# Retention gates of four heads as two folded pairs, and the first mixing pair begun inside the last head

### Which function is being tuned?

```
(gq, gk, gv, gg, glr_f, glr_b, rq, rk, rv, rg, m_gla, m_ret) = split_columns(h @ w_in)
...
o_gla = rmsnorm(o_f + flip(o_b), gla_norm) * jax.nn.silu(heads(gg, GLA_HEADS))
...
o_ret = head_groupnorm(r_f + flip(r_b)) * jax.nn.silu(heads(rg, RET_HEADS))
...
y = jax.nn.sigmoid(m_gla) * (o_gla @ w_branch_gla) + jax.nn.sigmoid(m_ret) * (o_ret @ w_branch_ret)
```

### What was edited?

The plain gate products of heads 4 to 7 (four tiles) become two folded pairs, `ga2` (heads 4 and 5) and `ga3` (heads 6 and 7). Each odd head from head 3 on does the first four block products of a pair between its scores and its values, and the head behind it the last three; head 7 does the first four of `mg0`, whose last three come after its values. VectorE's weight differences and sums, and ScalarE's copies and silus, are spread over the same heads. The folded token rows are made after head 2 and not after head 3. The modulation tiles are placed behind other tiles of the stream, and the sums of `mg0` come between the two sets of row scalings. The rest of the program is as it was.

```diff
-ADA_BEHIND = {"gk": 1, "gv0": 2, "gv1": 2, "rk": 2, "rv0": 2, "rv1": 2, "rq": 1, "gate": (0, 1, 1, 1, 1, 0, 0, 0)}
+ADA_BEHIND = {"gk": 1, "gv0": 2, "gv1": 2, "rk": 2, "rv0": 2, "rv1": 2, "rq": 1, "gate": (0, 0, 1, 0), "ga2": 2, "ga3": 0, "mg0": 1}
...
-    for i in range(7):
-        if i + 1 < HEADS:
-            sums.append(f"fac{i + 1}")
+    for i in range(HEADS - 1):
+        sums.append(f"fac{i + 1}")
         tile(f"gate{i + 1}")
         ada(ADA_BEHIND["gate"][i + 1])
-    pair("mg0")
+    for name in ("ga2", "ga3", "mg0"):
+        pair(name)
+        ada(ADA_BEHIND[name])
...
+            def part_copied(name, n, parts, firsts):
...
+            def gate_copied(p, n):
+                if p > 2 and n < 2:
+                    act.wait_ge(act_step, gate_at[2 * p - 2 + n])
+                part_copied(f"ga{p}", n, [parts_g], [parts_g[:, 3, :]])
+            def gate_silus(p, odd):
+                act.wait_ge(sum_taken, NO[f"ga{p}.3"] + 1)
+                act.wait_ge(values_taken, 2 * p - 1 + odd)
+                for j in range(NT):
+                    act.activation(gate[odd][:, j, :], parts_g[:, ((3, 0), (2, 1))[odd][j], :], ACT.Silu).then_inc(act_step, 1)
+                    gate_at[2 * p + odd] = step.one()
             decays(0)
             copy("gate0", gate[0], func=ACT.Silu)
-            for i in range(8):
-                if i + 1 < 4:
-                    decays(i + 1)
-                elif i < 7:
-                    turned(i + 1)
-                if i < 7:
-                    if i >= 1:
-                        act.wait_ge(values_taken, i)
-                    copy(f"gate{i + 1}", gate[(i + 1) % 2], func=ACT.Silu)
-                else:
-                    preload(ACT.Sqrt)
-                    act.wait_ge(head_var, 1)
-                    act.activation(hr[:, :], hv[:, :], ACT.Sqrt).then_inc(head_root, 1)
+            for i in range(HEADS - 1):
+                decays(i + 1)
+                if i >= 1:
+                    act.wait_ge(values_taken, i)
+                copy(f"gate{i + 1}", gate[(i + 1) % 2], func=ACT.Silu)
+            for p in range(2, 4):
+                turned(2 * p)
+                for n in range(3):
+                    gate_copied(p, n)
+                turned(2 * p + 1)
+                gate_silus(p, 0)
+                gate_silus(p, 1)
+            for n in range(3):
+                if n == 2:
+                    act.wait_ge(act_step, gate_at[7])
+                part_copied("mg0", n, [parts_m], [sig[0][:, 0, 0:256]])
+            preload(ACT.Sqrt)
+            act.wait_ge(head_var, 1)
+            act.activation(hr[:, :], hv[:, :], ACT.Sqrt).then_inc(head_root, 1)
...
+            def folded_begun(name, w0, w1, acts, features=False):
+                at, part, fold = folded_at(name)
+                assert at == done.n
+                for _ in range(4):
+                    done.one()
+                product = product_of(at, acts, features)
                 product(2, lambda h, f, k: h[:, k, 0:128], w0[:, 0:4, :], True).then_inc(part_ready, 1)
...
+            def folded_second(name, w0, w1, acts, features=False):
+                at, part, fold = folded_at(name)
+                product = product_of(at, acts, features)
                 pe.wait_ge(rows_folded, FOLDED_ROWS[name])
                 product(0, lambda h, f, k: f[:, 3, k, :], w1[:, 4:8, :], True).then_inc(part_ready, 1)
                 pe.wait_ge(part_taken, part + 1)
                 product(2, lambda h, f, k: h[:, 4 + k, 0:128], w0[:, 4:8, :], False).then_inc(part_ready, 1)
...
+            def folded_fourth(name, w0, w1, acts, features=False):
+                at, part, fold = folded_at(name)
+                product = product_of(at, acts, features)
                 pe.wait_ge(part_taken, part + 2)
                 pe.wait_ge(weights_folded, fold + 1)
                 product(0, lambda h, f, k: f[:, 0, k, :], w0[:, 0:4, :], False).then_inc(sum_ready, 1)
...
+            def folded_ended(name, w0, w1, acts, features=False):
+                at, part, fold = folded_at(name)
+                product = product_of(at, acts, features)
                 pe.wait_ge(weights_folded, fold + 3)
                 product(1, lambda h, f, k: f[:, 1, k, :], w1[:, 4:8, :], True).then_inc(sum_ready, 1)
                 pe.wait_ge(part_taken, part + 3)
                 product(2, lambda h, f, k: f[:, 2, k, :], w1[:, 0:4, :], True).then_inc(sum_ready, 1)
                 pe.wait_ge(weights_folded, fold + 4)
                 product(3, lambda h, f, k: h[:, 4 + k, 128:256], w0[:, 4:8, :], True).then_inc(sum_ready, 1)
...
+                heads_in = [(hl, folds_h)]
                 if i + 1 < HEADS:
                     before_factors(i + 1)
-                if i < 7:
                     token_rows(f"gate{i + 1}", tile(), hl)
                     pool_tiles(ADA_BEHIND["gate"][i + 1])
+                elif i % 2 == 1:
+                    name = f"ga{(i + 1) // 2}" if i < 7 else "mg0"
+                    w = tile(), tile()
+                    pool_tiles(ADA_BEHIND[name])
+                    folded_begun(name, *w, heads_in)
+                    folded_second(name, *w, heads_in)
+                    folded_fourth(name, *w, heads_in)
+                else:
+                    folded_ended(name, *w, heads_in)
                 pe.wait_ge(scores_taken, i + 1)
...
-            folded("mg0", tile(), tile(), [(hl, folds_h)])
+            folded_ended("mg0", *w, heads_in)
...
+            def weights_first(name, w0, w1):
                 at, part, fold = folded_at(name)
-                b11, b21, b12, b22 = w0[:, 0:4, :], w0[:, 4:8, :], w1[:, 0:4, :], w1[:, 4:8, :]
+                b11, b12, b22 = w0[:, 0:4, :], w1[:, 0:4, :], w1[:, 4:8, :]
                 dve.wait_ge(part_ready, part + 1)
                 dve.tensor_tensor(b11, b12, b11, ALU.subtract).then_inc(weights_folded, 1)
                 dve.tensor_tensor(b12, b22, b12, ALU.subtract).then_inc(weights_folded, 1)
+            def weights_third(name, w0, w1):
+                at, part, fold = folded_at(name)
+                b11, b22 = w0[:, 0:4, :], w1[:, 4:8, :]
                 dve.wait_ge(part_ready, part + 2)
                 dve.wait_ge(weights_folded, fold + 2)
                 dve.tensor_tensor(b22, b22, b11, ALU.subtract).then_inc(weights_folded, 1)
+            def weights_fourth(name, w0, w1):
+                at, part, fold = folded_at(name)
+                b21, b22 = w0[:, 4:8, :], w1[:, 4:8, :]
                 dve.wait_ge(part_ready, part + 3)
                 dve.wait_ge(weights_folded, fold + 3)
                 dve.tensor_tensor(b21, b22, b21, ALU.subtract).then_inc(weights_folded, 1)
...
+            def gates_summed(name):
+                at, part, fold = folded_at(name)
+                p, b = parts_g, part_banks(at, 0)
+                dve.wait_ge(sum_taken, at)
+                dve.wait_ge(sum_ready, at + 1)
+                dve.wait_ge(part_taken, part + 2)
+                S(dve.tensor_tensor(p[:, 1, :], b[0], p[:, 1, :], ALU.subtract))
+                step.one()
+                dve.wait_ge(sum_ready, at + 2)
+                S(dve.tensor_tensor(p[:, 2, :], b[1], p[:, 0, :], ALU.add))
+                step.one()
+                settle()
+                dve.wait_ge(sum_ready, at + 3)
+                S(dve.tensor_tensor(p[:, 0, :], b[2], p[:, 2, :], ALU.add))
+                step.one()
+                settle()
+                dve.tensor_tensor(p[:, 2, :], b[0], p[:, 2, :], ALU.add).then_inc(sum_taken, 1)
+                dve.tensor_tensor(p[:, 1, :], p[:, 1, :], p[:, 0, :], ALU.add).then_inc(sum_taken, 2)
+                dve.wait_ge(sum_ready, at + 4)
+                dve.tensor_tensor(p[:, 0, :], p[:, 0, :], b[3], ALU.subtract).then_inc(sum_taken, 1)
...
-                elif i < 7:
+                else:
                     decayed(i)
+                if i >= HEADS - 1 and i % 2 == 1:
+                    name = f"ga{(i + 1) // 2}" if i < 7 else "mg0"
+                    w = ring_tiles(PAIR_AT[name])
+                    weights_first(name, *w)
                 if i + 1 < HEADS:
                     gla_factors(i + 1)
                 elif i < 7:
                     ret_factors(i + 1)
+                if i >= HEADS and i % 2 == 0:
+                    gates_summed(name)
+                elif i >= HEADS - 1:
+                    weights_third(name, *w)
                 dve.wait_ge(values, i + 1)
-                dve.wait_ge(sum_taken, NO[f"gate{i}"] + 1)
+                if i < HEADS:
+                    dve.wait_ge(sum_taken, NO[f"gate{i}"] + 1)
+                else:
+                    dve.wait_ge(act_step, gate_at[i])
...
-                        if i == 6:
-                            decayed(7)
                     else:
                         last.then_inc(values_taken, 1)
-                if i == 3:
+                if i == 2:
                     rows_fold(hl, folds_h, ((0, 4),))
```

(59 more changed lines are left out.)

### What did one profiled run look like?

One profiled execution on the slowest core, in us unless ns is written; L12 is line 12 of the kernel. 1 busy time (PEld: TensorE's weight loads), 2 busy tenths in 40 slices (PEclk: granted clock), 3 DMA queues, 4 the chain that ended last, 5 costly groups with the idle time before them and its releaser, 6 DMA issues.

```text
span 1127.0 us, 16975 instructions
## 1 busy us (share of the span) xinstructions
PE 1088.3 (97%) x6746; PEld 825.4 (73%) x6760; DVE 634.0 (56%) x1274; ACT 311.5 (28%) x719; POOL 223.7 (20%) x307
## 2 busy tenths in 40 slices
PE   7999999999999999999999998999898999999998
PEld 6789888898887888885555554478667859997443
DVE  1355345433666676544666666438876436767456
ACT  4370010026432312151111110253584332221000
POOL 0065597850690030000000000020031000000000
PEclk9999999999999999999999999999989999999999
DMA  9942333472256445578999999934301423445441
GB/s 381 425 185 113 149 150 149 154 305 75 75 187 264 183 152 195 201 294 315 425 425 426 424 425 425 409 124 165 136 1 60 165 75 129 171 149 205 169 149 38
DMA packets 35297, 243.69 MB, mean 216 GB/s; under 512 B 4000, under 2 KB 4256, under 8 KB 6544
## 3 DMA queue, kind: packets, MB, share of 16 engines
q1 hardware_dynamic: 33776, 236.29, 53.7%
q0 software_dynamic: 864, 4.16, 1.0%
q10 hardware_dynamic: 576, 2.11, 0.5%
HBM read 240.45 MB, written 2.10 MB: 215 GB/s over the span
## 4 chain that ended last, share of the span: by engine, by line
PE 83%; DVE 5%; DMA 4%; ACT 4%; issue 2%; SPq 1%; ACTq 0%; DVEq 0%
PE bank L1507 21%; PE bank L1504 11%; PE bank L1920 9%; PE bank L2279 9%; PE bank L1484 7%; DMA arena<-in_stream 4%; PE bank L1950 4%; PE bank L1555 4%; PE bank L1475 2%; PE bank L1871 1%; PE bank L1880 1%; PE bank L1714 1%; PE bank L2256 1%; PE bank L1766 1%; PE bank L1769 1%
## 5 line engine op out<-in xcount | busy, mean ns | idle before, releaser
L1507 PE MATMUL bank<-ring,arena 128*128 128x256 f32 x784 | 174.5, 380 | 1.8 <-ACT arena L1332 0.7
L1507 PEld LDWEIGHTS bank<-ring,arena 128*128 128x128 f32 x784 | 147.9, 190 | 22.8 <-ACT arena L1332 1.0
L744 POOL TENSOR_SCALAR ring<-ring,sc,consts 128x256 f32<-128x256 f32 x128 | 96.1, 765 | 96.5 <-DMA ring<-in_stream 50.5
L931 ACT ACTIVATE arena<-bank 128x256 f32<-128x256 f32 x90 | 32.5, 381 | 190.8 <-PE bank L1507 155.3
L1484 PE MATMUL bank<-ring,arena 128*128 128x256 f32 x320 | 71.0, 380 | 0.9 <-DMA ring<-in_stream 0.9
L1484 PEld LDWEIGHTS bank<-ring,arena 128*128 128x128 f32 x320 | 60.3, 190 | 10.2 <-DMA ring<-in_stream 1.4
L1504 PE MATMUL bank<-arena,ring 128*128 128x128 f32 x528 | 63.0, 275 | 0.0
L1504 PEld LDWEIGHTS bank<-arena,ring 128*128 128x128 f32 x528 | 61.7, 192 | 0.5
L1920 PE MATMUL bank<-ring,arena 128*64 128x256 f32 x512 | 57.2, 381 | 0.9 <-DMA ring<-in_stream 0.9
L1484 PE MATMUL bank<-ring,hTl 128*128 128x256 f32 x256 | 56.6, 379 | 0.0
L1920 PEld LDWEIGHTS bank<-ring,arena 128*64 128x64 f32 x512 | 36.4, 137 | 24.8 <-issue 8.0
(11 more groups left out here) (544 smaller groups left out, 2026.0 us busy)
## 6 DMA issues: line engine op xcount, KB each, us to landing
ring<-in_stream SPq DMA_DIRECT2D x163, 1024.0 KB, 7.3
arena<-in_stream SPq DMA_DIRECT2D x38, 1024.0 KB, 15.1
hTc<-in_stream SPq DMA_DIRECT2D x9, 1024.0 KB, 13.6
hTl<-in_stream SPq DMA_DIRECT2D x8, 1024.0 KB, 12.6
consts<-in_consts ACTq DMA_DIRECT2D x1, 1344.0 KB, 10.9
arena<-in_mem SPq DMA_DIRECT2D x2, 512.0 KB, 4.4
arena<-in_x SPq DMA_DIRECT2D x1, 1024.0 KB, 18.3
arena<-in_ctx SPq DMA_DIRECT2D x1, 1024.0 KB, 23.5
```

What stands on the lines that cost most here:

```text
L744: pool.tensor_scalar(wk, wk, scv[:, k, 0:1], ones[:, 0:1], ALU.mult, ALU.mult).then_inc(ada_step, 1)
L931: ins = act.activation((p[:, 0, :], p[:, 1, :], first)[n], b, ACT.Copy)
L1507: mm = pe.matmul(b, lhs(*source, k), rhs[:, k, :], start=(start and k == 0), stop=(k == 3), skip_group_check=True)
```

### What were the times without the change?

| what | us |
|---|---|
| median of three runs (lowest, highest) | 1130.09 (1129.86, 1132.26) |
| the profiled execution's own time | 1129.11 |
| its span in the profile | 1127.0 |
| TensorE matmul busy | 1088.3 (97%) |
| VectorE busy | 634.0 (56%) |
| ScalarE busy | 311.5 (28%) |
| GpSimd busy | 223.7 (20%) |

### Did it help?

New time over old: 1.0025, so close to no change.

The changed kernel takes 1134.81 us (median of 11 runs, 1131.71 to 1136.40) beside 1130.85 us for the kernel before on the same chip in the same job (11 runs, 1129.75 to 1133.89). The ratio is 1.0025, with a 95% interval of 1.0013 to 1.0037: slower by about a quarter of a per cent (the quotient of the two medians, 1.0035, lies in the interval too). On the 1130.09 us that stand above for the kernel before, the ratio gives 1132.9 us. The profiled execution of the changed kernel took 1133.12 us, its span is 1131.0 us. Executions of one kernel differ by up to 6 us, the longer ones at a lower mean granted clock (the changed kernel with its fold one head earlier: 1127.36 to 1129.55 us at 0.997, 1131.36 to 1133.36 us at 0.991 to 0.994), which is more than the effect studied here, so the marks inside the traces decide, not the medians alone.

A forecast was written before the change was run, and what follows sets the result against it. TensorE was taken to bound the heads: about -5.2 us from saved matmuls and waits, eaten by new waits and the chain behind the last head, sum about +0.7 us. Predicted 1130.8 us, 1126.4 to 1133.8.

The forecast's parts named there:

- The matmuls saved: In the heads, four plain gates cost 27.6 us, two folded pairs 24.2, so 3.4 us of matmuls leave the path.
- The wait for the fold: In head 3, TensorE waits 2 us after the first block product for the token rows' fold, ending near 305.6 us.
- The way to the slower side that I named: GpSimd stretches VectorE's list, each odd head waits a microsecond more: about 1133.5 us; slower by over 0.2% had 0.27.
- Head 5's waits: In head 5, the first block product waits for VectorE's sums, the third for ScalarE's copy: 1.5 us together.
- The chain behind the last head: After head 7's values, VectorE's and ScalarE's chain of about 14.6 us outlasts TensorE's work; transposes end near 371.9, not 371.2.

### Why the prediction named the parts and missed the main size

What was forecast: 1130.8 us, between 1126.4 and 1133.8, with a time within 0.2% as the likeliest case. What came: slower by 0.25% (0.13 to 0.37), 1132.9 us by the ratio on the 1130.09 us of the kernel before; the median of the runs themselves is 1134.81, beside 1130.85 for the kernel before in that job. The forecast lies 2 us below the 1132.9; the kernel is slower, and the interval leaves open whether by more than the 0.2% to which a chance of 0.27 was given.

**The main cause.** VectorE's list in head 3 became longer than TensorE's work there: 14.3 us from the fold to the third weight difference, 10.0 with GpSimd idle, where head 3 took 11.8 us before. The token rows' fold was put into this list right behind head 2, where VectorE has no idle time, along with the weight differences of the gate pair, while GpSimd's work on the modulation tiles stretched those instructions. TensorE waited 1.86 us for the fold, and head 4 began 3.7 us late (315.83 us in place of 312.13). Two runs show it. With nothing changed but the fold done one head earlier, where VectorE waits for ScalarE, head 4 began at 311.94 us, the router's product behind the heads' transposes, the first code that is as it was, came at 371.06 us in place of 374.40 (371.20 before), and the kernel took 1131.47 us, 1.0002 of the kernel before (0.9986 to 1.0018). With GpSimd held back until head 4 was done and the fold left where it was, head 4 began at 313.59 us. So of the 3.9 us between 311.94 and 315.83 the place of the fold makes 1.65 by itself, and GpSimd's stretching adds 2.2. That head 7 then began at 343.80 us, level with the early fold (343.75), in place of 347.81, is the sum of two different things: the 1.65 us are still lost in head 3, and the 1.6 us that the kernel with the early fold loses in head 5 are gone.

By heads, from scores to scores, the changed kernel takes 3.8 us more than the kernel before in head 3, 1.7 less in head 4, 1.8 more in head 5, 1.7 less in head 6, and 1.2 more from head 7's scores to the product behind the transposes: 3.3 us in all.

**The matmuls saved: right.** Two pairs of folded tiles in place of four plain products were to save 3.4 us. With the early fold, head 7's scores start 2.05 us ahead of the kernel before, 0.2 us of which were there at head 3's scores. The 1.6 us that are missing lie in head 5: two waits of 0.17 and 0.89 us there, and the gaps as TensorE stops and starts again. With GpSimd held back, head 5 has no wait and is 1.6 us shorter (11.23 us in place of 12.79).

**The wait for the fold: right as a wait, too small as a cost; this is the step that failed.** TensorE was to wait 2 us in head 3 for the fold at its new place, and the wait was 1.86 us. But I counted it once, as idle time of TensorE, and took VectorE's list behind it at the lengths of the rows that I had (1.22 us for a difference). Head 3 as a whole lost 3.8 us in place of 2. In the trace the differences behind the fold took 1.54 to 1.74 us and the factors of head 4 5.1 us, where they take 1.22 and 2.7 us with GpSimd idle. The fifth block product of the first gate pair, the first one of head 4, started at 316.69 us, 3.9 us later than with the early fold. The way to the slower side that I named, GpSimd stretching VectorE's list so that each odd head waits a microsecond more, 1133.5 us, is in its cause the one that came; I had it as the less likely. It came unevenly: 1.8 us more than counted in head 3, 0.3 in head 5, 0.4 in head 7.

The Trainium skill, "SBUF — State Buffer", section "Who interferes with whom", says that a VectorE instruction with two inputs in SBUF contends with a GpSimd instruction that reads SBUF, and one with at most one SBUF input outside the two-port modes does not. The trace agrees: differences and factors, both inputs in SBUF, were stretched (1.22 to 1.74 us, 2.7 to 5.1 us), while the copy of the scores from PSUM took 0.68 us with GpSimd busy and with GpSimd idle.

**Head 5's waits: right.** TensorE was to wait 1.5 us there for VectorE's sums of the gate pair and for a copy by ScalarE; the two waits were 0.37 and 0.89 us.

**The chain behind the last head: right in its length, late in its start.** From the end of head 7's values to the end of the transposes 14.6 us were forecast, and 14.71 us were measured (359.69 to 374.40). The values ended 2.5 us later than forecast (359.69 in place of 357.2), and that is the whole miss at this mark: 374.40 in place of 371.9. Some 1.9 us of it were there at head 7's scores (347.81; the forecast's terms give 345.9). Another 0.4 us came in head 7, where the first product of the mixing pair waits 0.43 us for VectorE's sums of the second gate pair, a wait that the forecast did not have. The last 0.2 are arithmetic: the forecast's own terms add up to 357.4 and not 357.2. With only the first mixing pair begun in the last head, and all gates plain, the kernel took 1130.93 us, 1.0007 of the kernel before (0.9993 to 1.0020): what this part wins in waits, VectorE's and ScalarE's uncovered work gives back.

**Where the saving went, also with the fold well placed.** With the early fold the lead of 2.05 us at head 7's scores has shrunk to 0.14 us at the product behind the transposes. The last head's first block product waits 1.14 us for VectorE's sums of the second pair, the sums of the modulation wait 1.20 us, and the transposes are paced by ScalarE: its table load starts right behind its own row scalings (360.86 to 364.16 us), then come the sigmoid and the copies, and TensorE waits 1.02 us for them among the transposes. So even then 3.4 us of matmuls less bring nothing that can be measured.

**A theory that fell on the way.** Behind the wait for the fold, TensorE's granted clock went from 1.00 to 0.50, and three block products took 7.0 us (305.40 to 312.37) in place of 5.2. I took this for half of the loss. With four unused matmuls in the gap the clock stayed at 1.00, and the time stayed too (1134.25 us; the block product at the beginning of head 4 came 0.2 us earlier): VectorE was not done sooner (its third weight difference ended at 316.4 us in both), so the low clock ran in time that would have been a wait.

What stays open: how much the stretching in heads 3 to 5 is worth in the total time was not measured, since holding GpSimd back also delayed transfers that it issues (VectorE waited 13.3 us for the biases). The marks in the heads are all that this run gives. Whether the clock falls behind the wait for the fold in every execution is open too; one execution of each kernel was traced.

### What carries over to other kernels?

When work moves from an engine that is full to one that is half idle, look at where that engine's idle time lies, not at its share: VectorE was busy 60% of heads 3 to 6 before, yet had no gap at the one place where the fold went, and a gap of 5 us one head earlier. Price its new list with the lengths that its instructions have beside the busy GpSimd, and count a prerequisite that is put in the middle of a list as a delay of all that stands behind it. And a wait that is gone is only won if the next engine in line is done: follow the saving to a mark behind the change before it is booked.

### What did the runs show of the hardware?

- An idle time of 1.86 us of TensorE was followed by a granted clock of 0.50 (1.2 GHz), which was back at 1.00 about 5 us after the wait ended. With the idle time at 1.35 us (GpSimd held back), and with it filled by unused matmuls, the clock stayed at 1.00. One trace each, and they show no limit: a wait of 1.81 us for ScalarE further on in the program left the clock at 1.00 in the kernel before (850.29 us) and in the changed kernel (854.30), and it stood at 0.50 behind the same wait with the early fold (852.66). In that last trace it also fell to 0.50 at 496 to 498 us, where TensorE had not waited for more than 20 us. The Trainium skill, "TensorE: Matmul & The Clock Gate", section "What's actually happening" of Part 1, says that the throttled state is the default and activity releases it. The trace agrees in that the clock came back under TensorE's work (block products from 305.40 us on), and in the levels, 1.2 and 2.4 GHz. I had not expected the clock to fall in this stretch at all.
- A VectorE difference of 128x1024 took 1.22 us with GpSimd idle and up to 1.75 us beside it; a product of 128x512 took 0.68 and up to 1.21 us. GpSimd pays as well: four of its sums of 128x256 took 5.50 us beside VectorE's list of head 3, and 3.14 us in the kernel before, where VectorE was idle beside them.
